# The first expert's rows in a mixture-of-experts decoder: an indirect DMA or products with the selection

## What was changed

For expert 0, the indirect DMA and the eight turns are left out. In their place TensorE multiplies, for each of the eight chunks of 128 channels, the two blocks of `res` (x in SBUF, tokens on partitions) with `sel`, and adds both in the same PSUM banks that the turned rows had. The results have channels on partitions and slots in columns, as the turned rows had. These 16 float32 products come ahead of the row list, which is still made for expert 0, as its norms come from the same product. VectorE works out the gates, then the low parts of the rows, then takes the row list and the slot norms from PSUM; before, it took the row list and the norms first. The second pass keeps its indirect DMA.

```diff
--- before.py
+++ after.py
@@ -491,7 +491,8 @@
 
             def experts(p):
 
-                gather_rows(E * p)
+                if p:
+                    gather_rows(E * p)
                 gather_rows(E * p + 1)
                 if p == 0:
                     output_rows()
@@ -1210,11 +1211,14 @@
                 if p:
                     dve.wait_ge(s_gtp, p)
                 select(where, 0)
-                slot_rows(E * p)
                 if p == 0:
+                    gates()
+                    gathered(0, None)
+                    slot_rows(0)
                     slot_norms(0)
-                    gates()
-                gathered(E * p, E * STEPS * p if p else None)
+                else:
+                    slot_rows(E * p)
+                    gathered(E * p, E * STEPS * p)
 
                 def expert(e, first, final=False):
                     u0 = moe_unit(p, e, 0)
@@ -1539,9 +1543,19 @@
                                           start=b == 0, stop=b == 1)
                 mm.then_inc(s_ix, 1)
 
+            def select_rows():
+
+                pe.wait_ge(s_g, NB)
+                for c in range(NC):
+                    for b in range(NB):
+                        mm = nc.tensor.matmul(ps[:, 5 + c // 4, (c % 4) * P:(c % 4 + 1) * P], res[:, b, c * P:(c + 1) * P],
+                                              sel[:, b * SLOTS:(b + 1) * SLOTS].bitcast(F32), start=b == 0, stop=b == 1)
+                    if c % 4 == 3:
+                        mm.then_inc(s_gath, 1)
+
             def gather(idx):
 
-                pe.wait_ge(s_xg, 16 * (idx + 1))
+                pe.wait_ge(s_xg, 16 * idx)
                 for c in range(NC):
                     mm = nc.tensor.transpose(ps[:, 5 + c // 4, (c % 4) * P:(c % 4 + 1) * P], x_slots[:, c * P:(c + 1) * P], ident[:, :])
                     if c % 4 == 3:
@@ -1568,8 +1582,11 @@
                     pe.wait_ge(s_const, 7)
                 else:
                     pe.wait_ge(s_acc, 8 * p)
+                if p == 0:
+                    select_rows()
                 slot_rows(E * p)
-                gather(E * p)
+                if p:
+                    gather(E * p)
 
                 def expert(e, first, final=False):
                     u0 = moe_unit(p, e, 0)
```

## What the kernel has to compute

```python
def moe_swiglu(h, w_router, w_gu, w_down):   # h = rms_norm(x, ffn_pre_g[1]); D = 1024, F = 3584, E = 8
    logits = (h @ w_router).astype(jnp.float32)
    top_vals, top_idx = lax.top_k(logits, 2)
    top_w = jax.nn.softmax(top_vals, axis=-1)
    gates = jnp.sum(jax.nn.one_hot(top_idx, 8) * top_w[..., None], axis=-2)
    out = jnp.zeros_like(h)
    for e in range(8):                       # swiglu: gu = h @ w_gu; (silu(gu[:F]) * gu[F:]) @ w_down
        out = out + swiglu(h, w_gu[e], w_down[e]) * gates[..., e:e + 1]
    return out
```

## Where the time went without the edit

| what | value |
|---|---|
| time, median of 3 runs | 1644.67 us (1643.29 to 1646.05) |
| profiled execution: time, span | 1643.12 us, 1641.3 us |
| mean granted TensorE clock | 0.985 |
| TensorE matmul busy | 1570.4 us (96%) |
| VectorE busy | 1286.3 us (78%) |
| ScalarE busy | 1086.3 us (66%) |
| GpSimd busy | 55.3 us (3%) |
| DMA, mean over the span | 283 GB/s, 465.04 MB |
| TensorE busy, 800 to 900 us | 100.00 us, DMA share 0.98 at 374 GB/s |
| TensorE busy, 1100 to 1500 us | 397.46 us, DMA share 0.97 at 374 GB/s |

### Profiler output for the unedited kernel

One profiled execution on the slowest core, in us unless ns is written; L12 is line 12 of the kernel. 1 busy time (PEld: TensorE's weight loads), 2 busy tenths in 40 slices (PEclk: granted clock), 3 DMA queues, 4 the chain that ended last, 5 costly groups with the idle time before them and its releaser, 6 DMA issues.

```text
span 1641.3 us, 22020 instructions
## 1 busy us (share of the span) xinstructions
PE 1570.4 (96%) x7716; PEld 1325.2 (81%) x7716; DVE 1286.3 (78%) x1500; ACT 1086.3 (66%) x1408; POOL 55.3 (3%) x91
## 2 busy tenths in 40 slices
PE   7999999998989996999999999999999999999996
PEld 7898888887988884788888888888888887887884
DVE  5955445455797755799899999999999999999996
ACT  5555444445566644678778778778778777778773
POOL 1100000000000000003000000000000000000100
PEclk9999999999999997999999999999999999999998
DMA  9535454553420436697999999999999999999992
GB/s 376 189 146 190 172 190 179 215 194 141 166 93 26 180 116 244 243 380 272 371 380 376 372 378 377 372 376 371 376 378 368 375 381 361 374 395 358 411 394 81
DMA packets 66732, 465.04 MB, mean 283 GB/s; under 512 B 7392, under 2 KB 7536, under 8 KB 12528
## 3 DMA queue, kind: packets, MB, share of 16 engines
q1 hardware_dynamic: 62160, 447.98, 71.2%
q0 software_dynamic: 4240, 15.21, 2.5%
q10 hardware_dynamic: 272, 1.05, 0.2%
HBM read 458.44 MB, written 5.78 MB: 283 GB/s over the span
## 4 chain that ended last, share of the span: by engine, by line
PE 56%; issue 35%; DVE 6%; POOL 1%; ACT 1%; DMA 0%; POOLq 0%; DVEq 0%; ACTq 0%
PE ps L314 53%; DVE buf_b L1062 3%; PE ps L1438 1%; DVE w_lo L298 1%; PE ps L1271 1%; POOL stat L405 0%; PE ps L1546 0%; POOL row L375 0%; DVE buf_c L971 0%; POOL stat L402 0%; ACT w_hi L291 0%; DMA buf_c<-x_rows,slot_row 0%; DVE buf_b L933 0%; PE ps L1504 0%; PE ps L1538 0%
## 5 line engine op out<-in xcount | busy, mean ns | idle before, releaser
L298 DVE TENSOR_TENSOR w_lo<-raw,w_hi 128x1024 fp32r<-128x1024 f32 x838 | 982.4, 1220 | 202.0 <-ACT w_hi L291 201.3
L291 ACT ACTIVATE w_hi<-raw 128x1024 fp32r<-128x1024 f32 x838 | 842.4, 1056 | 323.2 <-PE ps L314 315.3
L314 PE MATMUL ps<-w_hi,xt_hi 128*128 128x512 f32 x1552 | 614.1, 396 | 2.1 <-DVE xt_lo L1160 1.6
L314 PE MATMUL ps<-w_lo,xt_hi 128*128 128x512 f32 x1552 | 606.5, 391 | 0.0
L314 PE MATMUL ps<-w_hi,xt_lo 128*128 128x512 f32 x1552 | 605.1, 390 | 0.0
L314 PEld LDWEIGHTS ps<-w_hi,xt_hi 128*128 128x128 f32 x1552 | 292.0, 188 | 63.4 <-issue 5.2
L314 PEld LDWEIGHTS ps<-w_lo,xt_hi 128*128 128x128 f32 x1552 | 291.8, 188 | 62.4
L314 PEld LDWEIGHTS ps<-w_hi,xt_lo 128*128 128x128 f32 x1552 | 292.3, 188 | 58.6
L314 PE MATMUL ps<-w_hi,hn_hi 128*128 128x512 f32 (+1 forms) x304 | 117.4, 386 | 3.1 <-DVE hn_lo L839 1.7
L314 PE MATMUL ps<-w_lo,hn_hi 128*128 128x512 f32 (+1 forms) x304 | 116.6, 384 | 0.0
L314 PE MATMUL ps<-w_hi,hn_lo 128*128 128x512 f32 (+1 forms) x304 | 116.6, 383 | 0.0
(11 more groups left out here) (221 smaller groups left out, 1016.5 us busy)
## 6 DMA issues: line engine op xcount, KB each, us to landing
raw<-stream SPq DMA_DIRECT2D x419, 1024.0 KB, 7.0
row<-rows POOLq DMA_DIRECT2D x10, 512.0 KB, 4.8
y_rows<-buf_b POOLq DMA_DIRECT2D x7, 512.0 KB, 9.1
buf_b<-mem SPq DMA_DIRECT2D x2, 1024.0 KB, 6.1
res<-x SPq DMA_DIRECT2D x1, 1024.0 KB, 17.7
buf_a<-stream SPq DMA_DIRECT2D x1, 1024.0 KB, 6.9
buf_v<-stream SPq DMA_DIRECT2D x1, 1024.0 KB, 8.9
buf_b<-stream SPq DMA_DIRECT2D x1, 1024.0 KB, 4.8
```

Source lines behind the costliest of these rows:

```text
L291: nc.scalar.activation(w_hi[:, r % SPLIT, o], source(u, early)[:, o], ACT.Copy).then_inc(s_hi, 1)
L298: ins = nc.vector.tensor_tensor(w_lo[:, r % SPLIT, o], source(u, early)[:, o], w_hi[:, r % SPLIT, o].bitcast(F32), ALU.subtract)
L314: mm = nc.tensor.matmul(out_ap, lhs, rhs, start=start and i == 0, stop=stop and i == 2)
```

## Measured

Run time stayed within half a per cent, down by 0.34%.

The changed kernel takes 1639.09 us (median of 8 runs, 1636.95 to 1639.71) against 1644.74 us for the kernel before on the same chip (8 runs, 1642.40 to 1646.05). The ratio is 0.9966, with a 95% interval of 0.9957 to 0.9974: 5.65 us, or 0.34%, faster. The profiled execution took 1638.62 us with a span of 1636.8 us, its mean granted clock is 0.987 (0.985 before).

A forecast was written before the change was run, and what follows sets the result against it. Nothing was throughput bound: one serial chain ran from router to first expert product. An earlier start (2.6 us) and less low clock (up to 2.3) made 4.9 us, 4.5 counted: 1644.67 - 4.5 = 1640.2 us, range 1637.4 to 1643.6.

The forecast's parts named there:

- The DMA and the turns leave the path: Router to first expert product: 4.14 us DMA and eight turns go, 16 float32 products come, 7.0 us at the low clock.
- The clock rises about 5 us into the products: In the new products: 11 done by 653.2, the rest 1.0 us, expert products from near 654.8, gaining 2.6 us.
- the wrong last wait: Ahead of the first expert product: row list 0.5 us after the products, first half of gathered rows out by 654.0.
- The expert products no longer spend 4.7 us at the low clock: Start of expert work: TensorE stays busy, so the 4.7 us at low clock shrink by half, up to 2.3 us gained.
- The gates were hidden and stay so: Ahead of the expert products: the gates were already hidden and stay hidden; no time was counted for them.
- The shift reaches the end: Expert work to kernel end: runs on TensorE, weight loads restart with the products, 4.5 of 4.9 us counted.
- the discount of 0.4 us: Gain carried to the kernel's end: 4.5 us counted of the 4.9 us gained at the start of the expert work.
- The way to a slower kernel: New products: 0.55 us each, low clock throughout, clock rising 4.7 us after first expert product; kernel ends at 1645.3 us.

## Review

### Why the prediction was right

The kernel was forecast at 1640.2 us and took 1639.09, a gain of 5.65 us where 4.5 were forecast. The main cause of the outcome: the indirect DMA of 4.14 us and the turns of the gathered rows are off the serial path from the routing to the first expert product, which comes 3.28 us sooner, and TensorE is busy up to that product, so that the expert work starts at 2.4 GHz in place of 4.7 us at 1.2 GHz, worth 2.2 us more. The two give 5.45 us at the first SiLU of expert 0, and the same distance stands near the end of the last expert (5.49).

Each part was shown by itself as far as the clock allows. With the DMA merely left out and other rows turned in its place, the first expert product came 4.82 us sooner than before, but it started at the low clock again, 2.9 us of it. Its first SiLU was only 0.18 us ahead of that of the changed kernel, whose path is 1.54 us longer, and it took 1639.41 us; medians with intervals of some 2 us each way can't rank the two. With the DMA, the turns and the length of the path kept (9.36 us against 9.40) and TensorE only kept busy by unused products, the kernel took 1642.35 us, 2.0 us less than before (ratio 0.9988, 0.9979 to 0.9997).

Point by point:

- *The DMA and the turns leave the path, 16 products of 0.44 us at the low clock and 0.22 at full clock come in.* Right. The first eight took 3.50 us at the low clock, forecast 3.5, and behind the clock's rise a product took 0.22 us, two records that start 0.11 us apart. The page "FP8 and Floating Point Precision" of the Trainium skill (section "TensorE Precision Notes") has true float32 as four passes through the array; an estimate from it is 4 x 128 columns / 2.4 GHz = 0.213 us, and this trace agrees.
- *The clock rises about 5 us into the products, and the expert products begin 6.6 us behind the first of them, for a gain of 2.6 us.* This is the term that was mis-sized. The clock rose after 3.1 us, the expert products began 5.98 us behind the first product, and the gain was 3.28 us. The forecast also named the wrong last wait: it had the row list finish last, but the low parts of the rows on VectorE did, 5.85 us behind the start of the first product (forecast 5.8), with the row list out 0.2 us before. The 5 us were carried over from the 4.7 us at the low clock in the kernel before, with no reason that they should repeat; that the clock rose earlier and not later was luck.
- *The expert products no longer spend 4.7 us at the low clock, up to 2.3 us.* Right in kind and nearly in size: 4.7 us of low clock went, worth 2.2 us. The page "TensorE: Matmul & The Clock Gate" of the Trainium skill (section "Terms") puts the penalty at the time at the low clock x (1 - K/N), here one half, by which it would be 2.4 us, an estimate. The traces give 0.47 of the time. The start of one expert product and the next are 0.426 us apart at the low clock and 0.2265 at full clock, and 1 - 0.2265/0.426 is 0.47.
- *The gates were hidden and stay so.* True of the new kernel, but only because the change moved them. With VectorE's old order put back, the row list waits for all the new products, the norms and gates follow it, and the first expert product came 2.79 us later; TensorE was idle for 3.14 us ahead of it, the clock fell 1.16 us behind it, and the kernel took 1643.96 us. With TensorE kept busy through most of that idle time the clock didn't fall, and it took 1642.09 us. So the reordering on VectorE is a condition for the gain and no detail beside it.
- *The shift reaches the end; 4.5 of the counted 4.9 us.* Right, and the discount of 0.4 us, for which the forecast gave no reason, wasn't needed: the distance at the first SiLU was still there 940 us later. The first weight load behind the start of the experts also moved up, from 18.3 us behind the selection to 12.9.
- *The way to a slower kernel, products of 0.55 us each and a low clock throughout.* It didn't occur, since each took 0.44 us.

The time of the clock's rise depends on more than TensorE being at work: the rise came 3.1 us into the work behind the selection in the changed kernel and in two others that begin with the same products, and 6.6 us into it in two kernels that begin with the short products of the row list, kept the DMA and filled the wait for it with unused products. Whether the kind of the first products or their place in time makes the difference wasn't tried. With that wait filled and the time behind the turns left idle, the clock fell again behind the first expert product, and nothing was gained that is clear of the noise (1643.81 us, ratio 0.9996, 0.9986 to 1.0006).

One trace is one execution, and the runs of one kernel spread by 1.5 to 6.4 us. The gains of the medians and those at the first SiLU agree within about 1 us: 5.65 and 5.45 for the change, 5.4 and 5.6 with the DMA left out and other rows turned, 0.9 and 1.1 with VectorE's old order, 2.3 and 2.7 with that order and TensorE kept busy, 2.0 and 2.2 with the old path and TensorE kept busy, 1.0 and 0.0 with only the wait for the DMA filled. How the gain of the changed kernel splits between path and clock in the executions that weren't profiled stays open.

### What to carry to other kernels

Where a serial stretch leads into a long run of TensorE work, count two things: when the first product starts, and at which clock. A transfer that is replaced by products on TensorE may pay for more than its latency, as the products also stand in for idle time; a shorter path with idle time in it may gain no more than a longer one without. When work is put in front of a chain, look at every engine whose queue holds something that now waits for it, and move what is independent ahead.

### What the runs showed of the hardware

- Behind a gap of 2.05 us in TensorE's work the clock fell, 0.1 us behind the end of the gap; behind one of 3.14 us it fell 1.16 us behind the end. Both times the low clock lasted 3.4 us, although TensorE was busy throughout it. A gap of this length doesn't always end so: near the end of the changed kernel TensorE was idle for 2.00 us up to 1620.35, and the clock stayed at full speed for 5.3 us more, with TensorE at work for the first 2.1 of them. Ahead of the 2.05 us TensorE had turned rows for some 0.9 us, ahead of the 2.00 us it had run expert products; no run tells whether this is the reason.

```profile
659.99 0.66 PE L314 MATMUL ps<-w_hi,xt_hi 128*128 128x512 f32 x1 [2.05 <-DVE xt_lo L1160]
```

```profile
1620.35 0.50 PE L1570 MATMUL ps<-ys_hi,sel_t 128*128 128x512 f32 x1 [2.00 <-DVE ys_lo L1175]
```

- With TensorE at work without a gap, the clock rose 3.1 us behind the start of the work in three executions and 6.6 us in another (and 6.6 us in one with a single gap of 0.18 us). The three began with 128-column products, the two with four records of 2 columns, 1.0 us in all.
- The indirect DMA of 128 rows of 4 KB took 4.13 and 4.14 us from issue to landing on an otherwise idle set of queues. The page "DMA: Bandwidth & Descriptors" of the Trainium skill (section "Anatomy of one DMA — SWDGE (gpsimd) path") fits 2.0 us plus bytes / 436e3 for a DMA issued from GpSimd, an estimate of 3.2 us for these 524,288 bytes. The measurement, which also has the issue on GpSimd in it, is 0.9 us above.
